# A mixture-of-experts step on one core: one ring of ten weight buffers and a loop body of five expert pairs

## The chip, the core and the metric

The kernel runs on one core of a Trainium2 chip. The metric is the device time of one execution in microseconds (us). Before the change, three runs gave a median of 1271.64 us (1271.21 to 1274.15).

## The reference, cut to what matters

One layer of a hybrid decoder, all in float32, for a prompt of 256 tokens (plus 16 meta tokens) and 8 running sequences with one new token each. The first part (the front) is a latent attention and a pooling mixer, gated and projected back to 1024 columns. The second part is a mixture of 32 experts, 4 of them for each token:

```python
logits = t @ w_router + b_router
top_v, top_i = lax.top_k(logits, TOP_K)          # 4 of 32
gates = jax.nn.softmax(top_v, axis=-1)
...
def expert_block(args):
    xb, ei = args
    gu = xb @ w_gate_up[ei] + b_gate_up[ei]       # 1024 x 2048
    gate = jnp.minimum(gu[:, :D_FF], SWIGLU_LIMIT)
    up = jnp.clip(gu[:, D_FF:], -SWIGLU_LIMIT, SWIGLU_LIMIT)
    act = gate * jax.nn.sigmoid(gate * SWIGLU_ALPHA)
    return ((up + 1.0) * act) @ w_down[ei] + b_down[ei]   # 1024 x 1024
```

Every expert's weights are read once: 32 x (1024 x 2048 + 1024 x 1024) numbers of 4 bytes, 402.7 MB. The result goes through a last RMS norm with `final_norm_g`.

## The kernel before, in words

All of SBUF that the kernel uses is one tensor, `arena`, of 55200 floats in each of 128 partitions; names are ranges of it, and a range can carry several names whose lives don't overlap. Each engine runs its own program in order, with semaphores between them (`wait_ge`, `then_inc`).

**The front** (PE lines 486 to 896) ends in the output projection (`project`, line 766), the norm (`turn_h2`), the router (`logits`), and the choice of experts, about 325 us into the execution. The ring's memory holds the attention's caches and weights during the front.

**The experts** run as 16 pairs, two experts at a time; the matmuls of the one expert write the upper 64 rows of PSUM and those of the other the lower 64. A pair (`pair`, line 911) is on PE: a transpose of the weighted choice (line 918), four groups of gate-up matmuls (line 949; group c reads the chunks 2c and 2c+1), four bias matmuls (line 960) behind group 0, the gather of the next pair's tokens (line 907), the transposes of the hidden rows (line 971), two groups of down matmuls (line 1000; chunks 8 and 9, then 10 and 11), and the sum back into the tokens (lines 1012 and 1016). Each group waits for both of its chunks. Pair 0 is written out (`first`), pairs 1 to 14 are one loop body (line 1022), and pair 15 is written out (`last`).

**A chunk** is 128 x 4096 floats, 2 MB, and one DMA (`load`, line 363, issued at line 365). A pair has 12: 8 of `w_gate_up` and 4 of `w_down`, so there are 192 in all. SP issues them all, in order, each behind a wait for its buffer.

**The buffers**: `slot`, six buffers in a ring, each with a semaphore `slot_free[s]` that PE raises when it is done with the buffer. Chunk c goes to slot c % 6. Three more, `spare` (line 225), take the chunks 6, 7 and 8 of pair 0 and are not used again; because of them the chunks of pair 0 and the first three of pair 1 are issued in an order written out by hand (lines 379 to 396):

```python
load_slots(0, 0, range(4))
...
load(0, 6, spare[0], in_wo[0])
...
load_slots(0, 0, range(4, 6))
load(0, 8, spare[2], in_p)
sp.wait_ge(top_ready, 1)
load(0, 7, spare[1], in_wo[1])
for c in range(3):
    sp.wait_ge(slot_free[c], 2)
    load(1, c, slot[c], in_chunk[c])
load_slots(0, 0, range(9, 12))
load_slots(1, 1, range(3, 2 * NSLOT))
```

**At the end** DVE adds pair 15's part (line 1628) and normalises (line 1665, with `final_g`, which SP loads at line 386), and SP writes the result out.

Of the kernel before, what the change touches and what calls it, by code (L numbers as in the profile page):

```python
# [51 lines left out]
NSLOT = 6  # L52
# [18 lines left out]
def build(nc, a, o):  # L71
    with ExitStack() as ctx:
# [7 lines left out]
        def at(start, n):  # L80
            return arena[:, start:start + n]
# [7 lines left out]

        ring0 = take(NSLOT * SLOT)  # L90
        slot = [at(ring0 + SLOT * c, SLOT) for c in range(NSLOT)]
# [14 lines left out]
        assert cache0 + NBUF * PAGES * (C + R) + NB * C <= ring0 + NSLOT * SLOT  # L106
# [4 lines left out]
        w_p = slot[5].rearrange("p (k n) -> p k n", k=KD)  # L111
# [3 lines left out]
        start = take(NT * D)  # L115
        xn = at(start, NT * D).rearrange("p (t d) -> p t d", t=NT)
        x_in = xn
        vals = xn
        h2 = xn
# [7 lines left out]
        mT = at(start, KD * TQ).rearrange("p (k t) -> p k t", k=KD)  # L127
        start = take(CT * H * NO)
        norm2_start = start
# [6 lines left out]
        w_pool = at(take(G * 256), G * 256).rearrange("p (g n) -> p g n", g=G)  # L136
        start = take(3 * T)
        r_bc = at(start, 2 * T).rearrange("p (k t) -> p k t", k=2)
# [4 lines left out]
        ones = at(take(P), P)  # L143
        vrow = at(take(P), P)[0:VECS, :]
        vecT = at(take(VECS), VECS)
        small = at(take(64), 64)
# [8 lines left out]
        overlay = top[0]  # L155
# [29 lines left out]
        def part(n, rows=P):  # L185
# [9 lines left out]
        y_short = r_bc.rearrange("p k t -> p (k t)")[:, 0:512]  # L195

        top_front = top[0]
        top[0] = overlay
        lg = at(take(NT * NE), NT * NE).rearrange("p (t e) -> p t e", t=NT)
        top8 = at(take(NT * 8), NT * 8).rearrange("p (t e) -> p t e", t=NT)  # L200
        rt = at(hT0 + 3 * D, 4 * NT * NE).rearrange("p (n t e) -> p n t e", n=4, t=NT)
        sel = at(take(NT * NE), NT * NE).rearrange("p (t e) -> p t e", t=NT)
        rank = at(take(QT * NE), QT * NE).rearrange("p (t e) -> p t e", t=QT)
        gates = at(take(NT * NE), NT * NE).rearrange("p (t e) -> p t e", t=NT)
        most = at(take(2), 2)
        most_i = at(take(2), 2).bitcast(I32)
        pick = at(take(QT * P), QT * P).rearrange("p (t u s) -> p t u s", t=QT, u=2)
        pickg = at(take(QT * P), QT * P).rearrange("p (t u s) -> p t u s", t=QT, u=2)
        pickT = at(hT0 + 4 * D, QT * P).rearrange("p (t n) -> p t n", t=QT)
        sample_gate = at(take(NP), NP)  # L210
        xg = at(norm2_start + SLOT, KD * P).rearrange("p (k s) -> p k s", k=KD)
# [4 lines left out]
        gatesT = xn[P - NE:P, 2, 0:NT * P].rearrange("p (t n) -> p t n", t=NT)  # L216
        b_gu = at(take(512), 512)
        pick_bias = at(take(P), P)
# [4 lines left out]

        final_g = at(norm2_start + SLOT + KD * P, D)
        spare = [at(take(SLOT), SLOT), at(norm2_start, SLOT), at(take(SLOT), SLOT)]
        assert norm2_start + SLOT + KD * P + D <= con0 + sum(n for _, n in FRONT)
        top[0] = max(top[0], top_front)

# [13 lines left out]
        in_bias, in_b_down = sem("in_bias"), sem("in_b_down")  # L242
# [32 lines left out]
        pe_gab, gab_exp, sig_ready, pe_y, y_merged = (  # L275
            sem(n) for n in ("pe_gab", "gab_exp", "sig_ready", "pe_y", "y_merged"))
# [7 lines left out]
        slot_free = [sem(f"slot_free{c}") for c in range(NSLOT)]  # L284
# [22 lines left out]
        def _(sp):  # L307
# [32 lines left out]
            for j in range(4):  # L340
                if j == 0:
                    sp.wait_ge(pe_ql, 1)
                    sp.wait_ge(pe_prow, 1)
                    sp.wait_ge(pooled_ready, G)
                    sp.wait_ge(p_sample, G + 1)
                else:
                    sp.wait_ge(pv_done, NB)
                dst = slot[j].rearrange("p (k u n) -> p k u n", k=KD, u=2)
                for u in range(2):
                    col = QKV + PW + u * D + j * 256  # L350
                    sp.dma_start(dst[:, :, u, :], win[:, :, col:col + 256]).then_inc(in_gab[j], 16)
            for n in range(2):
                if n == 1:
                    sp.wait_ge(pe_merge, 6)
                sp.dma_start(slot[4 + n].rearrange("p (k n) -> p k n", k=KD),
                             a["w_out"][0].rearrange("(k p) n -> p k n", p=P)[:, :, 512 * n:512 * n + 512]
                             ).then_inc(in_wo[n], 16)
# [16 lines left out]
            def pair_weights(p, n):  # L374
                load_slots(p, n, range(2 * NSLOT))

            load_slots(0, 0, range(4))
# [21 lines left out]
            with sp.If(count > CAP):  # L401
                with sp.Fori(0, PASSES - 1) as j:
                    with sp.Fori(0, NP) as p:
                        pair_weights(p, j * NP + p + NP)
# [82 lines left out]
        def _(pe):  # L487
# [276 lines left out]
            w_out = [slot[4 + n].rearrange("p (k n) -> p k n", k=KD) for n in range(2)]  # L764
# [15 lines left out]
            for h in range(H):  # L780
# [4 lines left out]
                w = slot[h // 2].rearrange("p (k u n) -> p k u n", k=KD, u=2)  # L785
# [42 lines left out]
                if h % 2:  # L828

                    pe.wait_ge(gab_exp, h + 1)  # L830
                    pe.sem_inc(slot_free[h // 2], 1)
# [42 lines left out]
            pe.sem_inc(slot_free[4], 1)  # L874
# [5 lines left out]
            pe.sem_inc(slot_free[5], 1)  # L880
# [30 lines left out]
            def pair(n, extra, ahead, first=False, last=False):  # L911
# [15 lines left out]
                for c in range(4):  # L927
                    s0 = 2 * (c % 3)
                    w = []
                    for e in range(2):  # L930
                        source = slot[s0 + e]
                        if c in (1, 2):

                            pe.wait_ge(in_chunk[s0 + e], 32 * n + (16 if s0 + e > 2 or first else 0))
                        elif first and c == 3:
                            pe.wait_ge(in_wo[e], 32)
                            source = spare[e]
                        elif first:
                            pe.wait_ge(in_chunk[e], 16)
                        else:  # L940

                            pe.wait_ge(in_chunk[e], 32 * n + 16 * (c // 3))
                        w.append(source.rearrange("p (k b n) -> p k b n", k=2, b=4))

                    order = ([(kk, b) for b in (0, 2, 1, 3) for kk in range(2)] if c == 3 else
                             [(kk, b) for kk in range(2) for b in range(4)])
                    for j, (kk, b) in enumerate(order):
                        for e in range(2):
# [3 lines left out]
                            if j == 7:  # L952
                                m.then_inc(slot_free[s0 + e], 1)
                        if c == 3 and j == 3:
                            m.then_inc(pe_gu, 1)
                    if c == 0:
                        pe.wait_ge(in_bias, 64)
# [16 lines left out]
                for c in range(2):  # L974
                    s0 = 2 + 2 * c
                    pe.wait_ge(hidT_act if c == 0 else hidT_dve, n + 1)
                    if last and c == 1:

                        pe.wait_ge(in_b_down, 16)
# [5 lines left out]
                    w = []  # L985
                    for e in range(2):
                        source = slot[s0 + e]
                        if s0 + e > 2:
                            pe.wait_ge(in_chunk[s0 + e], 32 * n + 32)
                        elif first:  # L990
                            pe.wait_ge(in_p, 32)
                            source = spare[2]
                        else:
                            pe.wait_ge(in_chunk[2], 32 * n + 16)
                        w.append(source.rearrange("p (k u n) -> p k u n", k=4, u=2))
                    order = ([(kk, u) for u in range(2) for kk in range(4)] if c == 1 else
                             [(kk, u) for kk in range(4) for u in range(2)])
                    for j, (kk, u) in enumerate(order):
                        for e in range(2):
# [3 lines left out]
                            if j == 7:  # L1003
                                m.then_inc(slot_free[s0 + e], 1)
# [16 lines left out]
            pair(0, False, True, first=True)  # L1021
            with pe.Fori(1, NP - 1) as p:
                pair(p, False, True)
            pair(NP - 1, False, False, last=True)
            pe.wait_ge(most_ready, 1)
            count = pe.value_load(most_i[0:1, 0:1], min_val=0, max_val=T)
            with pe.If(count > CAP):
                with pe.Fori(0, PASSES - 1) as j:
                    with pe.Fori(0, NP) as p:
                        pair(j * NP + p + NP, True, False)  # L1030

            pe.wait_ge(y_final, 1)
            pe.wait_ge(in_b_down, 16)
# [8 lines left out]
        def _(act):  # L1042
# [148 lines left out]
            def pair(n, extra, ahead, first=False):  # L1191
# [21 lines left out]
                for u in range(2):  # L1213
                    if u == 0:
                        act.wait_ge(pe_down, n + 1)
                    else:
                        act.wait_ge(slot_free[5], 2 * n + 3)
# [32 lines left out]
        def _(dve):  # L1250
# [335 lines left out]
            def pair(p, n, extra, first, ahead):  # L1586
# [8 lines left out]
                for u in range(2):  # L1595
# [3 lines left out]
                    else:  # L1599
                        dve.wait_ge(slot_free[1], 2 * n + 3)  # L1600
# [141 lines left out]
```

## Time and profile before

| what | value |
|---|---|
| median of 3 runs | 1271.64 us (1271.21 to 1274.15) |
| the profiled execution | 1275.13 us |
| its span, first to last instruction | 1273.3 us |
| PE, matmul busy | 1159.5 us, 91% |
| DVE, ACT, POOL busy | 329.1, 157.6, 39.4 us |
| mean granted TensorE clock | 0.979 of 2.4 GHz |
| DMA | 448.64 MB, mean 352 GB/s over the span |

The profile shows one execution. Times of its rows count from the first instruction. A float32 matmul of the program stands in it as two MATMUL records. "idle before <-releaser" names what an engine had waited for. q1 is the DMA queue on which SP's loads run, q8 and q14 are those on which engines fetch their own instructions. The share of a queue is the time of its packets over 16 DMA engines times the stretch.

### The profile page before, as it was taken

The numbers are of one execution on the slowest core, as the hardware profiler recorded it, in microseconds if no ns is written. First come the engines' busy times: TensorE is split into PE (matmuls) and PEld (weight loads), VectorE is DVE, ScalarE is ACT, GpSimd is POOL, SyncE is SP. The second block draws the span as 40 slices with busy tenths as digits, with TensorE's granted clock in tenths as the row PEclk, the third lists the DMA queues.
The fourth block names the chain that finished last, engine by engine and source line by source line (L and its number), as shares of the span: only waits on it lengthen the run. The fifth ranks groups of instructions, "written<-read, shape, count | busy, mean of one in ns | idle before, by whom it ended". The sixth has DMA issues, their size and how long they took to land. (4 is left out here: it accounts for less than half of the span.)

```text
span 1273.3 us, 14579 instructions
## 1 busy us (share of the span) xinstructions
PE 1159.5 (91%) x5969; PEld 549.8 (43%) x5969; DVE 329.1 (26%) x576; ACT 157.6 (12%) x309; POOL 39.4 (3%) x62
## 2 busy tenths in 40 slices
PE   5999999999999988989898989889898989898976
PEld 3767767755444333434243433334333434333321
DVE  2244446544032121212031221212121302112123
ACT  2224322212110000101010100000010101000001
POOL 3051100000000000000000000000000000000000
PEclk9999999999999999999999999999999999999988
DMA  9366470466689999999999999999999999999990
GB/s 325 98 211 238 151 229 35 184 237 243 261 346 404 429 429 428 429 428 428 428 429 429 429 428 429 428 428 428 428 429 428 428 428 428 428 428 428 428 384 36
DMA packets 46794, 448.64 MB, mean 352 GB/s; under 512 B 4514, under 2 KB 14286, under 8 KB 21029
## 3 DMA queue, kind: packets, MB, share of 16 engines
q1 hardware_dynamic: 44645, 428.75, 80.8%
q0 software_dynamic: 1792, 18.88, 3.9%
q10 hardware_dynamic: 328, 0.60, 0.2%
q8 instruction: 21, 0.34, 0.1%
q14 instruction: 8, 0.07, 0.0%
HBM read 446.76 MB, written 1.68 MB: 352 GB/s over the span
## 5 line engine op out<-in xcount | busy, mean ns | idle before, releaser
L949 PE MATMUL ps<-arena 128*64 128x512 f32 x2048 | 470.3, 613 | 68.2 <-DMA arena<-in_w_gate_up 61.0
L949 PEld LDWEIGHTS ps<-arena 128*64 128x64 f32 x2048 | 164.0, 141 | 362.2 <-issue 352.5
L1000 PE MATMUL ps<-arena 128*64 128x512 f32 x1024 | 227.8, 598 | 10.0 <-DMA arena<-in_w_down 5.2
L1044 ACT ACTIVATE arena<-ps 128x512 f32<-128x512 f32 (+11 forms) x177 | 94.7, 555 | 401.1 <-PE ps L1000 219.3
L1601 DVE TENSOR_SCALAR arena<-ps 128x512 f32<-128x512 f32 x32 | 22.1, 692 | 470.8 <-PE ps L949 470.8
L1000 PEld LDWEIGHTS ps<-arena 128*64 128x64 f32 x1024 | 77.6, 137 | 149.7 <-issue 149.2
L1207 ACT ACTIVATE arena<-arena 128x512 f32<-128x512 f32 x32 | 20.2, 630 | 546.8 <-DVE arena L1601 546.8
L1623 DVE SCALAR_TENSOR_TENSOR arena<-arena 72x1024 f32<-72x1024 f32 x16 | 20.5, 1280 | 243.4 <-ACT arena L1044 243.4
L907 PEld LDWEIGHTS ps<-arena 128*128 128x128 f32 x512 | 58.4, 192 | 13.1 <-issue 12.2
L907 PE MATMUL ps<-arena 128*128 128x128 f32 x512 | 61.4, 278 | 0.1
L790 PE MATMUL ps<-arena 128*128 128x264 f32 x256 | 59.6, 387 | 0.0
L790 PEld LDWEIGHTS ps<-arena 128*128 128x128 f32 x256 | 47.6, 190 | 8.2 <-issue 0.6
L1628 DVE TENSOR_TENSOR arena<-arena,ps 128x1024 f32<-128x1024 f32 x32 | 37.6, 1217 | 11.8 <-PE ps L1016 11.8
L1612 DVE TENSOR_TENSOR arena<-arena 128x512 f32<-128x512 f32 x32 | 34.1, 1067 | 1.1
L629 PE MATMUL ps<-arena 128*128 128x128 f32 x256 | 32.6, 275 | 0.6 <-issue 0.6
L1012 PE MATMUL ps<-arena 128*128 128x512 f32 x64 | 31.7, 618 | 0.0
L1016 PE MATMUL ps<-arena 128*128 128x512 f32 x64 | 30.1, 592 | 0.0
L629 PEld LDWEIGHTS ps<-arena 128*128 128x128 f32 x256 | 27.9, 140 | 5.0 <-issue 4.9
L773 PE MATMUL ps<-arena 128*128 128x512 f32 x64 | 28.4, 597 | 0.0
L1476 DVE RECIPROCAL arena<-arena 128x528 f32<-128x528 f32 x8 | 27.6, 3455 | 0.3
L1363 DVE COPY arena<-ps 128x512 f32<-128x512 f32 x32 | 21.5, 688 | 20.6 <-PE ps L629 20.4
L1606 DVE SCALAR_TENSOR_TENSOR arena<-arena 128x512 f32<-128x512 f32 x32 | 22.1, 692 | 1.2
(281 smaller groups left out, 679.3 us busy)
## 6 DMA issues: line engine op xcount, KB each, us to landing
arena<-in_w_gate_up SPq DMA_DIRECT2D x128, 2048.0 KB, 17.1
arena<-in_w_down SPq DMA_DIRECT2D x64, 2048.0 KB, 17.2
arena<-in_w_in SPq DMA_DIRECT2D x8, 1024.0 KB, 9.5
arena<-in_w_out SPq DMA_DIRECT2D x2, 2048.0 KB, 11.7
arena<-in_w_in SPq DMA_DIRECT2D x2, 1088.0 KB, 11.9
arena<-in_w_in SPq DMA_DIRECT2D x1, 2048.0 KB, 22.8
arena<-in_x_prompt SPq DMA_DIRECT2D x3, 512.0 KB
arena<-in_consts SPq DMA_DIRECT2D x1, 1046.5 KB, 7.8
```

The source lines that it names most:

```text
L629: m = nc.tensor.transpose(ps[:, 3 * (s % 2) + k, P * i:P * i + P], key[:, P * k:P * k + P], ident)
L773: m = mm(ps[:, bank, :], mT[:, k, P * t:P * t + P], w_out[n][:, k, :], start=(k == 0), stop=(k == KD - 1))
L790: m = mm(ps[:, 4 + u, 0:TM], w[:, kk, u, P * (h % 2):P * (h % 2) + P], hT[:, kk, META:T], start=(kk == 0), stop=(kk == KD - 1))
L907: m = mm(ps[:, 6 + k // 4, P * (k % 4):P * (k % 4) + P], h2[:, t, P * k:P * k + P], pick[:, t, :, :].rearrange("p u s -> p (u s)"), start= ...
L949: m = mm(ps[SL * e:SL * e + SL, b, :], xg[:, 2 * c + kk, SL * e:SL * e + SL], w[e][:, kk, b, :], start=(c == 0 and kk == 0), stop=(c == 3 ...
L1000: m = mm(ps[SL * e:SL * e + SL, u, :], hidT[:, 4 * c + kk, SL * e:SL * e + SL], w[e][:, kk, u, :], start=(c == 0 and kk == 0), stop=(c == ...
L1012: mm(ps[:, 2 + 2 * t, :], pickT[:, t, :], ye[:, 0:512], start=not last, stop=True, skip_group_check=last)
L1016: m = mm(ps[:, 3 + 2 * t, :], pickT[:, t, :], ye[:, 512:D], start=not last, stop=True, skip_group_check=last)
L1044: return act.activation(out, in_, ACT.Copy)
L1476: link(dve.reciprocal(sig[:, :, :], sig[:, :, :]))
L1612: dve.tensor_tensor(hid[:, at_u].rearrange("p (k q) -> p q k", k=4), *natural, ALU.mult).then_inc(hid_ready, 1)
L1628: dve.tensor_tensor(x[:, t, :], x[:, t, :], ps[:, 2 + 2 * t:4 + 2 * t, :].rearrange("p b n -> p (b n)"), ALU.add).then_inc(y_added, 1)
```

## The change

The ten buffers `slot[0]` to `slot[9]` form one ring for all 192 chunks: chunk i of the whole sequence (i = 12 x pair + c) goes to slot i % 10. Six lie in the old ring's memory (now named `low`, which the front uses as before), three behind `small`, over tensors of the front, and one (`late0`) over the last third of `xn`, `norm2_g`, `w_ukT`, `w_uv` and the router's weights. The smaller tensors of the experts (`sel`, `gates`, `rank`, `pick`, `pickg`, `xg`, `lg`, `b_gu` and others) move to ranges that the front has left. One semaphore, `chunk_free`, counts the chunks that PE is done with, and replaces the six `slot_free`; the end of the front's use of the low buffers is counted by `gab_done` and `wo_done`. Since 12 chunks and 10 slots come round after 60 chunks, the loop body on PE and on SP holds five pairs and runs twice; pair 0 and pairs 11 to 15 are written out. `final_g` is loaded into slot 2 behind the last chunk, no longer in the front. The bias of the down part shares the semaphore `in_bias`. ACT and DVE wait for `chunk_free` where they waited for a `slot_free`; what they compute is unchanged. The loop that runs only when an expert has more than 56 tokens, `If(count > CAP)`, keeps six buffers (`EXTRA`).

```diff
-NSLOT = 6
+NSLOT = 10
+NLOW = 6
...
-        spare = [at(take(SLOT), SLOT), at(norm2_start, SLOT), at(take(SLOT), SLOT)]
+        slot = low[0:4] + [at(spare0 + SLOT * j, SLOT) for j in range(3)] + low[4:6] + [at(late0, SLOT)]
+        final_g = slot[2][:, 0:D]
...
-            def load_slots(p, n, chunks):
-
-                for c in chunks:
-                    s = c % NSLOT
-                    sp.wait_ge(slot_free[s], 2 * n + 1 + c // NSLOT)
-                    load(p, c, slot[s], in_chunk[s])
...
+            def refill(p, r, rounds):
+
+                for c in range(12):
+                    i = 12 * r + c
+                    if i >= NSLOT:
+                        sp.wait_ge(chunk_free, rounds * 60 + i - NSLOT + 2 - i % 2)
+                        load(p, c, slot[i % NSLOT], in_chunk[i % NSLOT])
+
+            for c in range(4):
+                sp.wait_ge(gab_done, c + 1)
+                load(0, c, slot[c], in_chunk[c])
             sp.wait_ge(pe_wo, 2)
...
-            sp.dma_start(b_down, a["b_down"][0]).then_inc(in_b_down, 16)
-            load(0, 6, spare[0], in_wo[0])
+            sp.dma_start(b_down, a["b_down"][0]).then_inc(in_bias, 16)
+            for c in range(4, 7):
+                load(0, c, slot[c], in_chunk[c])
+            for n in range(2):
+                sp.wait_ge(wo_done, n + 1)
+                load(0, 7 + n, slot[7 + n], in_chunk[7 + n])
+            sp.wait_ge(top_ready, 1)
+            load(0, 9, slot[9], in_chunk[9])
+            refill(0, 0, 0)
+            with sp.Fori(0, 2) as g:
+                for r in range(1, 6):
+                    refill(g * 5 + r, r, g)
+            for r in range(1, 6):
+                refill(10 + r, r, 2)
+            sp.wait_ge(chunk_free, 12 * (NP - 1) + 4)
             sp.dma_start(final_g, a["final_norm_g"].rearrange("(a n) -> a n", a=1).to_broadcast([P, D])
                          ).then_inc(in_final, 16)
-            load_slots(0, 0, range(4, 6))
-            load(0, 8, spare[2], in_p)
-            sp.wait_ge(top_ready, 1)
-            load(0, 7, spare[1], in_wo[1])
-            for c in range(3):
-                sp.wait_ge(slot_free[c], 2)
-                load(1, c, slot[c], in_chunk[c])
-            load_slots(0, 0, range(9, 12))
-            load_slots(1, 1, range(3, 2 * NSLOT))
-            with sp.Fori(2, NP) as p:
-                pair_weights(p, p)
...
+            def ring(r, rounds):
+
+                def chunk(c):
+                    i = 12 * r + c
+                    s = i % NSLOT
+                    pe.wait_ge(in_chunk[s], rounds * 96 + 16 * (i // NSLOT + 1))
+                    return slot[s]
+                return chunk
...
                             if j == 7:
-                                m.then_inc(slot_free[s0 + e], 1)
+                                m.then_inc(chunk_free, 1)
...
             gather(1)
-            pair(0, False, True, first=True)
-            with pe.Fori(1, NP - 1) as p:
-                pair(p, False, True)
-            pair(NP - 1, False, False, last=True)
+            pair(0, ring(0, 0), False, True, first=True)
+            with pe.Fori(0, 2) as g:
+                for r in range(1, 6):
+                    pair(g * 5 + r, ring(r, g), False, True)
+            for r in range(1, 6):
+                pair(10 + r, ring(r, 2), False, r < 5, last=r == 5)
```

On SP, the loads of the experts' first chunks stood in this order before, from the biases on. The names in brackets are the semaphores that the load waits for; L365 is a chunk.

```order
L384 DMA arena<-in_b_down 32x1024
L365 DMA arena<-in_w_gate_up 128x4096
L386 DMA arena<-in_final_norm_g 128x1024
L365 DMA arena<-in_w_gate_up 128x4096 [waits slot_free4]
L365 DMA arena<-in_w_gate_up 128x4096 [waits slot_free5]
L365 DMA arena<-in_w_down 128x4096
L365 DMA arena<-in_w_gate_up 128x4096 [waits top_ready]
L365 DMA arena<-in_w_gate_up 128x4096 [waits slot_free0]
L365 DMA arena<-in_w_gate_up 128x4096 [waits slot_free1]
L365 DMA arena<-in_w_gate_up 128x4096 [waits slot_free2]
L365 DMA arena<-in_w_down 128x4096 [waits slot_free3]
L365 DMA arena<-in_w_down 128x4096 [waits slot_free4]
```

The same place now; L372 is a chunk.

```order
L389 DMA arena<-in_b_down 32x1024
L372 DMA arena<-in_w_gate_up 128x4096 x3
L372 DMA arena<-in_w_gate_up 128x4096 [waits wo_done]
L372 DMA arena<-in_w_down 128x4096 [waits wo_done]
L372 DMA arena<-in_w_down 128x4096 [waits top_ready]
L372 DMA arena<-in_w_down 128x4096 [waits chunk_free] x2
L398 UNCONDITIONAL_BRANCH
```

Behind the first four chunks there were five more that wait for nothing of the experts' stage, and there are six now; three chunks are issued together behind the biases where one and the gain were, and the chunks follow each other in the order in which PE reads them.

On PE, this is the end of the loop body before, from the second down group on, and the start of pair 15 behind it.

```order
L1000 MATMUL ps<-arena 64x512 [waits in_chunk5,in_chunk4,hidT_dve]
L1000 MATMUL ps<-arena 64x512 x15
L1012 MATMUL ps<-arena 128x512 [waits hid_ready,ye_ready,pickT_ready]
L1012 MATMUL ps<-arena 128x512
L1016 MATMUL ps<-arena 128x512 [waits ye_ready]
L1016 MATMUL ps<-arena 128x512
L1022 REGISTER_ALU
L1022 COMPARE_AND_BRANCH
L918 MATMUL ps<-arena 128x128 [waits pickg_ready,xg_ready]
```

The end of the first of the five pairs in the loop body now.

```order
L1004 MATMUL ps<-arena 64x512 [waits in_chunk3,in_chunk2,hidT_dve]
L1004 MATMUL ps<-arena 64x512 x15
L1016 MATMUL ps<-arena 128x512 [waits hid_ready,ye_ready,pickT_ready]
L1016 MATMUL ps<-arena 128x512
L1020 MATMUL ps<-arena 128x512 [waits ye_ready]
L1020 MATMUL ps<-arena 128x512
L949 MATMUL ps<-arena 128x128 [waits pickg_ready,xg_ready]
L949 MATMUL ps<-arena 128x128
```

The next pair follows without a branch; the branch back stands behind five such bodies, and was behind each one.

## Rows read from the trace of the kernel before

**Rows 1.** The page, part 1 and 2: busy time, and the span in 40 slices.

```profile
PE 1159.5 (91%) x5969; PEld 549.8 (43%) x5969; DVE 329.1 (26%) x576; ACT 157.6 (12%) x309; POOL 39.4 (3%) x62
...
DMA  9366470466689999999999999999999999999990
GB/s 325 98 211 238 151 229 35 184 237 243 261 346 404 429 429 428 429 428 428 428 429 429 429 428 429 428 428 428 428 429 428 428 428 428 428 428 428 428 384 36
```

**Rows 2.** Waits of PE from 320 us on: us in total, times, longest.

```profile
PE ps L949 <- DMA arena<-in_w_gate_up: 61.0, 29, 2.8
```

**Rows 3.** Timeline of PE: start, us, engine line op, [idle before <-releaser].

```profile
325.64 7.09 PE L949 MATMUL ps<-arena 128*64 128x512 f32 x32
...
359.44 13.96 PE L1000 MATMUL ps<-arena 128*64 128x512 f32 x64 [0.25 <-ACT arena L1044]
...
377.74 7.09 PE L949 MATMUL ps<-arena 128*64 128x512 f32 x32 [0.49 <-DVE arena L1628]
...
429.92 7.09 PE L949 MATMUL ps<-arena 128*64 128x512 f32 x32 [0.49 <-DVE arena L1628]
...
447.80 7.09 PE L949 MATMUL ps<-arena 128*64 128x512 f32 x32 [2.71 <-DMA arena<-in_w_gate_up]
...
1211.28 7.09 PE L949 MATMUL ps<-arena 128*64 128x512 f32 x32 [2.70 <-DMA arena<-in_w_gate_up]
1221.07 8.53 PE L949 MATMUL ps<-arena 128*64 128x512 f32 x32 [2.69 <-DMA arena<-in_w_gate_up]
```

**Rows 4.** DMA queues, 430 to 1200 us: every packet counted is of q1.

```profile
DMA packets 22665, 329.97 MB, mean 429 GB/s; under 512 B 2526, under 2 KB 2526, under 8 KB 2526
...
q1 hardware_dynamic: 22665, 329.97, 100.7%
```

**Rows 5.** Timeline of SP, the queue that issues the weight loads.

```profile
314.35 0.33 SPq L365 DMA_DIRECT2D arena<-in_w_gate_up  x1
...
332.75 0.80 SPq L365 DMA_DIRECT2D arena<-in_w_gate_up  x2
...
366.60 0.33 SPq L365 DMA_DIRECT2D arena<-in_w_gate_up  x1
...
384.83 0.80 SPq L365 DMA_DIRECT2D arena<-in_w_gate_up  x2
```

**Rows 6.** Landing of the two loads issued at 332.75 and 333.18.

```profile
DMA to landing us min/median/max: 7.2/10.1/12.9
```

**Rows 7.** Windows: us, PE, PEld, DVE, ACT, POOL busy (x); clock, DMA share, GB/s.

```profile
360.00:365.00 5.00, 5.00 (x26) 1.59 (x24) 0.00 (x0) 0.19 (x1) 0.00 (x0) 1.00 0.71 298
365.00:370.00 5.00, 5.00 (x26) 1.71 (x24) 0.00 (x0) 0.00 (x0) 0.00 (x0) 1.00 0.49 164
370.00:375.00 5.00, 5.00 (x20) 1.72 (x17) 0.70 (x1) 1.19 (x2) 0.00 (x0) 1.00 0.82 308
375.00:380.00 5.00, 4.50 (x19) 1.86 (x19) 3.69 (x5) 0.38 (x1) 0.00 (x0) 1.00 0.95 403
380.00:385.00 5.00, 5.00 (x28) 1.88 (x28) 0.00 (x0) 0.00 (x0) 0.00 (x0) 1.00 0.90 383
385.00:390.00 5.00, 5.00 (x28) 1.56 (x26) 0.00 (x0) 0.00 (x0) 0.00 (x0) 1.00 0.84 318
```

**Rows 8.** DMA queues, 330 to 430 us: packets, MB, share of 16 engines.

```profile
q8 instruction: 4, 0.07, 0.2%
```

**Rows 9.** DMA queues, 391 to 393 us, one instruction packet.

```profile
q8 instruction: 1, 0.02, 2.8%
```

**Rows 10.** Landing of the two loads issued at 384.83 and 385.26.

```profile
DMA to landing us min/median/max: 7.2/10.3/13.3
```

**Rows 11.** DMA queues, 393 to 430 us.

```profile
q8 instruction: 1, 0.02, 0.2%
```

**Rows 12.** DMA queues, 1214 to 1216 us.

```profile
q8 instruction: 1, 0.02, 3.4%
```

**Rows 13.** Timeline of DVE at the end: first product with the final gain.

```profile
1266.94 1.28 DVE L1665 SCALAR_TENSOR_TENSOR arena<-arena 128x1024 f32<-128x1024 f32 x1
```

More of the change, by code:

```diff
@@ L87, in take @@
             return start
-        ring0 = take(NSLOT * SLOT)
-        slot = [at(ring0 + SLOT * c, SLOT) for c in range(NSLOT)]
+        ring0 = take(NLOW * SLOT)
+        low = [at(ring0 + SLOT * c, SLOT) for c in range(NLOW)]
         w_uk = at(ring0, H * C)[0:NO, :].rearrange("p (h c) -> p h c", h=H)
@@ L110, in build @@
         w_kr = at(base + CT * H * (QK + P), KD * 2 * R).rearrange("p (k n) -> p k n", k=KD)
-        w_p = slot[5].rearrange("p (k n) -> p k n", k=KD)
+        w_p = low[5].rearrange("p (k n) -> p k n", k=KD)
         x = at(take(NT * D), NT * D).rearrange("p (t d) -> p t d", t=NT)
[L115 to L119, printed above, removed]
         hT0 = take(KD * T)
@@ L127, in build @@
         mT = at(start, KD * TQ).rearrange("p (k t) -> p k t", k=KD)
+        start = take(NT * D)
+        xn = at(start, NT * D).rearrange("p (t d) -> p t d", t=NT)
+        x_in = xn
+        vals = xn
+        h2 = xn
+        late0 = start + 2 * D
         start = take(CT * H * NO)
-        norm2_start = start
         norm2_g = at(start, D)
@@ L135, in build @@
         b_rt = at(start + KD * NE, NE)
-        w_pool = at(take(G * 256), G * 256).rearrange("p (g n) -> p g n", g=G)
+        pool0 = take(G * 256)
+        assert pool0 == late0 + SLOT
+        w_pool = at(pool0, G * 256).rearrange("p (g n) -> p g n", g=G)
         start = take(3 * T)
+        bc0 = start
         r_bc = at(start, 2 * T).rearrange("p (k t) -> p k t", k=2)
@@ L143, in build @@
         ones = at(take(P), P)
+        small = at(take(64), 64)
+        spare0 = top[0]
         vrow = at(take(P), P)[0:VECS, :]
         vecT = at(take(VECS), VECS)
-        small = at(take(64), 64)
         small2 = at(take(64), 64)
@@ L282, in build @@
             sem(n) for n in ("pe_logit", "top_ready", "e_top", "sel_ready", "pe_rank", "rank_ready", "most_ready"))
-        slot_free = [sem(f"slot_free{c}") for c in range(NSLOT)]
+        gab_done, wo_done, chunk_free = sem("gab_done"), sem("wo_done"), sem("chunk_free")
         x_zero, sum_kept, sample_added = sem("x_zero"), sem("sum_kept"), sem("sample_added")
@@ L401, in _ @@
             with sp.If(count > CAP):
+                sp.wait_ge(chunk_free, 12 * NP)
                 with sp.Fori(0, PASSES - 1) as j:
                     with sp.Fori(0, NP) as p:
-                        pair_weights(p, j * NP + p + NP)
+                        for c in range(12):
+                            s = EXTRA[c % 6]
+                            sp.wait_ge(chunk_free, (j * NP + p) * 12 + 12 * NP + c - 6 + 2 - c % 2)
+                            load(p, c, slot[s], in_chunk[s])
             for t in range(QT):
@@ L762, in score_head @@
                 mm(ps[:, 1, K0:K0 + LP], qT[:, h, P:2 * P], k[:, 0:LP], start=True, stop=True).then_inc(pe_s, 1)
-            w_out = [slot[4 + n].rearrange("p (k n) -> p k n", k=KD) for n in range(2)]
+            w_out = [low[4 + n].rearrange("p (k n) -> p k n", k=KD) for n in range(2)]
             def project(t, n, bank):
@@ L909, in gather, with uses, extra_ring, chunk @@
                 m.then_inc(pe_gather, 1)
-            def pair(n, extra, ahead, first=False, last=False):
+            def uses(s):
+                return 12 * NP // NSLOT + (s < 12 * NP % NSLOT)
+            def ring(r, rounds):
[5 more added lines that the diff above has]
+                return chunk
+            def extra_ring(m):
+                def chunk(c):
+                    s = EXTRA[c % 6]
+                    pe.wait_ge(in_chunk[s], m * 32 + 16 * (uses(s) + c // 6 + 1))
+                    return slot[s]
+                return chunk
+            def pair(n, chunk, extra, ahead, first=False, last=False):
                 if extra:
@@ L927, in pair @@
                 for c in range(4):
[L928 to L943, printed above, removed]
+                    w = [chunk(2 * c + e).rearrange("p (k b n) -> p k b n", k=2, b=4) for e in range(2)]
                     order = ([(kk, b) for b in (0, 2, 1, 3) for kk in range(2)] if c == 3 else
@@ L984, in pair @@
                                    start=True, stop=False, skip_group_check=True)
[L985 to L995, printed above, removed]
+                    w = [chunk(8 + 2 * c + e).rearrange("p (k u n) -> p k u n", k=4, u=2) for e in range(2)]
                     order = ([(kk, u) for u in range(2) for kk in range(4)] if c == 1 else
@@ L1029, in _ @@
                     with pe.Fori(0, NP) as p:
-                        pair(j * NP + p + NP, True, False)
+                        pair(j * NP + p + NP, extra_ring(j * NP + p), True, False)
             pe.wait_ge(y_final, 1)
-            pe.wait_ge(in_b_down, 16)
             for u in range(2):
```

71 lines of the change are left out of this document (34 added, 37 removed).

## The prediction

> **What bounds the kernel now.** First the page: PE is busy 91% of the span, but the DMA line stands at 9 from the thirteenth slice to the end, and the rate beside it doesn't move from 428 or 429 GB/s [rows 1]. So there are two candidates for the experts' stage, PE and the weight stream. The waits decide: from 320 us on PE waits 61.0 us for gate-up chunks, 29 times, never more than 2.8 us [rows 2]. The timeline then gives both rates. With all weights there, a pair takes PE 429.92 - 377.74 = 52.18 us [rows 3]. From pair 2 to pair 15 the third gate-up group, which both times starts on a landed chunk, comes 1211.28 - 447.80 = 763.48 us later, and 156 chunks lie between [rows 3]: 4.894 us a chunk, 58.7 us a pair. The stream sets the end and PE has 6.5 us to spare in each pair. From 430 to 1200 us the queues of the 16 DMA engines are full, 100.7% [rows 4]. There more buffers are worth nothing, since no transfer can go faster. What counts is how many chunks are left when the stream starts for good, and what it loses after that.
>
> It starts at 332.75 us, when PE has read pair 0's first chunks [rows 5]. 9 of 192 chunks are there by then, 183 are left. The first of them lands 7.2 us after its issue [rows 6], at 339.95. The chunk that releases pair 15's last gate-up group is the 179th. Without a loss it would land at 339.95 + 178 x 4.894 = 1211.1, but the group starts at 1221.07 [rows 3]: 10.0 us are lost. The DMA shares of 360 to 390 us say where: 0.71, 0.49, 0.82, 0.95, 0.90 and 0.84, which is 1.29 x 5 = 6.4 us of idle stream [rows 7]. Its cause is in SP's timeline: with six slots full, the next load must wait until PE has read the first down group, and is issued at 366.60; the ones behind it at 373.43 and 384.83 [rows 5]. By pair 2 the stream has fallen behind PE and the idling ends by itself. The other 3.6 us I put down to instruction fetches, below.
>
> **The change, part by part.**
>
> *One more chunk ahead.* Ten chunks are there when PE frees the first, not nine. The tenth waits for the router as one did before (314.35 [rows 5]), and is needed only in the down part of pair 0, at 359.44 [rows 3]. All others are issued earlier or at the same events. So 182 are left, and pair 15's release is the 178th: 339.95 + 177 x 4.894 = 1206.2. Worth 4.9 us.
>
> *Ten slots while PE is ahead.* PE frees chunks in twos from 332.7 us; in pair 0 eight are free by about 354.5, two more at 366.6, two more at 373.4. The stream starts at about 333.5 and takes 9.8 us for two, so it wants its ninth and tenth place at 333.5 + 39.2 = 372.7 us, and they are free since 366.6; the next at 382.5, free since 373.4; the next at 392, free since 384.8. It never waits. The 6.4 us go. Both terms are in one number: 1206.2 in place of 1221.07, 14.9 us less, which contains the 3.6 us as well and has now to be charged with fetches anew.
>
> *The longer program.* While PE executes new code, it fetches its own instructions over the same DMA engines: 4 packets of 16 KB in 100 us of pairs 0 to 2, two for each pair [rows 8], and none in the 770 us of the loop, whose body stays in its memory [rows 4]. What does one cost the stream? A packet lies on a single engine and takes it 2.8% of 16 engines x 2 us, 0.90 us [rows 9]. A chunk has landed only when all engines are through with it. The two loads issued at 384.83 and 385.26 land at 392.0 and 398.6 [rows 5, 10], 6.6 us apart for 4.9, with a fetch between [rows 9]: 1.6 late. In the first pair of loads it is 6.1 for 4.9, 1.2 late [rows 6]. Mean 1.4. But they don't add up. From 398.6, ten more chunks would be through at 447.5, and PE starts on the tenth at 447.80 [rows 3], 0.3 late though another packet was fetched [rows 11]. And between 1211.28 and 1221.07, which is 9.79 us or two chunks to the last digit [rows 3], a third packet [rows 12] cost nothing. On one engine each would have added its 0.90 at least. So at least three engines have served these three.
>
> Now the loop body is five pairs of some ten packets, and pairs 11 to 15 are written out. If nothing that is branched back to is kept, pairs 0 to 15 fetch about 2 x 16 = 32, say 35 with what is loaded again at the branch. Spread over 16 engines, the fullest gets 3, and 3 x 1.4 = 4.2 us is my value. Its ends: 35 x 0.90 / 16 = 2.0 us when only the mean counts, and 35 x 1.4 = 49 us all on one engine, which the three packets above speak against. If five bodies were kept, 22 packets, 2 for the fullest, 2.8 us.
>
> The Trainium skill (Runtime: NRT & Kernel Launch, section Instruction fetch mechanics) gives PE's instruction memory as 128 KiB, filled in blocks of 16 KiB in sequence, and says that a taken branch to a place outside it waits for a DMA. The packets of 16 KB and the loop without any agree with it; by its figure ten blocks don't fit, an estimate that asks for the 4.2 and not the 2.8.
>
> *The stop at the branch back*, once, before pair 6. At the start of a pair the gate-up groups have 6.5 us to spare, which hides a stop of that length altogether. A longer one delays only PE while SP's loads go on: the start of a pair comes 52.2 - 22 = 30 us behind that of its predecessor's last gate-up group (three groups of 7.09 [rows 3] and the bias make the 22), in which six chunks land; four are read by then and two held, so the stream has 8 x 4.9 = 39 us before it runs dry. I cost it at nothing. The bound above: a stop of over 39 us puts its excess on the end.
>
> *Edits with one answer.* SP's loads are issued while many others are outstanding, so its own longer program is hidden by the queue; q14's packets are half as large and fewer. `final_g` follows the last chunk (a quarter of a chunk, 1.2 us), lands at about 1210.4 + 4 x 4.9 + 1.2 = 1231, and is wanted at 1266.94 - 10.7 = 1256.2 [rows 13]. The load that leaves the front lay on idle engines. DVE and ACT wait for a count that rises with the same matmul. Moved tensors have the same shapes.
>
> *Sum.* The release comes at 1206.2 + 4.2 = 1210.4 in place of 1221.07: 10.7 us less. Behind it nothing is changed: 1275.13 - 1221.07 = 54.1 us in both. The profiled execution becomes 1264.4; it stood 3.5 us over the median of its runs, so the median goes from 1271.6 to 1260.9.
>
> **The rivals.**
>
> *Few engines serve the fetches* (the other side). For: two thirds of the code is now fetched in a full stream, and three packets are a small sample. Against: they fell on three engines. With k engines the fullest gets 35 / k, and the gain is gone when 35 x 1.4 / k = 14.9, so from k = 3 down it is slower. With three: 16.8 - 14.9, about 2 us slower, 1273.5; with two 24.5, so 1281. Between, with 4 to 7 engines, 12.6 to 7.0 us: 2 to 8 us faster, 1269.3 to 1263.8.
>
> *The idle stretch stays.* Were the stream held by something else between 360 and 390 us than by slots, the 6.4 us would stay: 14.9 - 6.4 - 4.2 = 4.3 us faster, 1267.3. For it: after 366.60 each restart takes some 2 us of its own. Against it: every idle stretch ends with an issue that PE had released.
>
> *PE becomes the bound.* From 325.64, fifteen pairs of 52.18 and 22 us to the fourth group give 1130 us, 80 before the stream's 1210. A stop would have to exceed 39 us first. The time would rise without a limit, but I see nothing that stops PE so long.
>
> **How the numbers follow.** Forecast (8 to 16 engines share the fetches, 1257 to 1264): 0.66. 4 to 7 engines: 0.12. Idle stays: 0.08. Three or fewer engines, or a long stop: 0.12. Something in the moved front, either way: 0.02. The range reaches from no charge for fetches at all, 1271.6 - 14.9 = 1256.7, to four engines, 1269.3: 1256.5 to 1269.5. About 0.3% (3.8 us) is what a measurement can tell from no change: faster is everything below 1267.8, which is the forecast, most of the 4 to 7 engines and most of the idle case, 0.81; same 0.07; slower 0.12.
>
> **What would show it.** Right: DMA share 1.00 from 335 us on with no gap at 360 to 390; SP's first load of the new ring at 332.75; PE's first wait for a chunk in pair 4 or later, not in pair 2; 4.89 us a chunk; pair 15's last gate-up group at about 1210; q8 packets all along, two for each pair, where there were none. Wrong: gaps in the DMA share after 340 us; more than 4.95 us a chunk over the loop, which would be fetches piling up on few engines; PE standing still before pair 6 for more than 10 us; a first pair that starts later than 325.6.

## The result

| kernel | median of the timed executions | the profiled one | its last gate-up group starts |
|---|---|---|---|
| before | 1271.64 us (7 runs, 1270.62 to 1274.37) | 1275.13 | 1221.07 |
| changed | 1268.04 us (7 runs, 1265.29 to 1269.57) | 1268.04 | 1214.06 |

The changed kernel takes 0.9964 of the time of before, 95% interval 0.9950 to 0.9978: 2.8 to 6.4 us less, 4.6 in the middle. Timed once more against 17 runs of before it was 0.9952 (0.9936 to 0.9968), 6.1 us less. I had forecast 10.7 us less. The measured median lies in the stated range of 1256.5 to 1269.5 us and moved the way that was forecast, but by less than half of the forecast size.

The page of the changed kernel, parts 2 and 3, for [rows 1]; in part 3 the columns are packets, MB, and share of 16 engines.

```profile
DMA  9356461467699999999999999999999999999980
GB/s 317 108 209 238 156 223 44 170 237 304 244 428 429 428 427 425 429 426 429 428 428 425 428 428 430 425 428 426 430 426 429 426 429 426 429 429 428 426 358 36
...
q1 hardware_dynamic: 44645, 428.75, 81.4%
...
q8 instruction: 49, 0.80, 0.3%
```

The stream is full from the twelfth slice on and not only from the fourteenth. q8 has 49 packets in the whole execution; before it had 21. Where the idle stretch of [rows 7] was, the windows of the changed kernel show none (us, busy time of PE, PEld, DVE, ACT, POOL, then clock, DMA share, GB/s):

```profile
360.00:375.00 15.00, 15.00 (x67) 5.22 (x64) 1.05 (x1) 1.20 (x2) 0.00 (x0) 1.00 1.01 427
375.00:390.00 15.00, 14.51 (x68) 5.24 (x68) 3.34 (x5) 0.39 (x1) 0.00 (x0) 1.00 1.01 430
```

The timelines of SP and of PE, for [rows 5] and [rows 3]. In PE's, 656.13 is the start of pair 6:

```profile
332.43 0.81 SPq L372 DMA_DIRECT2D arena<-in_w_down  x2
```

```profile
553.53 6.82 PE L964 MATMUL ps<-arena 128*64 128x512 f32 x20 [4.27 <-DMA arena<-in_w_gate_up]
...
656.13 0.41 PE L949 MATMUL ps<-arena 128*128 128x128 f32 x2 [3.78 <-issue]
...
1202.73 8.79 PE L964 MATMUL ps<-arena 128*64 128x512 f32 x32 [2.70 <-DMA arena<-in_w_gate_up]
1214.06 8.51 PE L964 MATMUL ps<-arena 128*64 128x512 f32 x32 [2.54 <-DMA arena<-in_w_gate_up]
```

The stream starts 0.3 us earlier than before, at 332.43. PE's first wait of some length for gate-up chunks is in pair 4, at 553.53. At 656.13 PE stands still for 3.78 us with nothing that it waits for in the program: this is the branch back before pair 6. The pair's last gate-up group, at 680.77, still had to wait 0.54 us for its chunks, so the stop cost nothing. And the last gate-up group of pair 15 starts at 1214.06 where I had 1210.4. Its predecessor started 11.33 us earlier, for two chunks that take 9.79.

The queues from 430 to 1200 us, for [rows 4]:

```profile
DMA packets 22605, 329.33 MB, mean 428 GB/s; under 512 B 2504, under 2 KB 2504, under 8 KB 2504
...
q1 hardware_dynamic: 22575, 328.85, 100.4%
q8 instruction: 28, 0.46, 0.2%
```

28 instruction packets where there were none; the rate falls from 429 to 428 GB/s. From 330 to 1214 us they are 33, near the 35 of the sum.

### The profile page after: what moved, and what is told of

The parts are those of the page before. It is cut to its first block and busy times, and to the rows that moved or that the text cites. A ratio compares the mean times of both kernels' runs of the same rounds, so it can differ in the third digit from the quotient of the medians.

```text
span 1266.2 us, 14447 instructions
## 1 busy us (share of the span) xinstructions
PE 1160.3 (92%) x5969; PEld 544.3 (43%) x5969; DVE 329.0 (26%) x576; ACT 157.8 (12%) x309; POOL 39.5 (3%) x62
## 5 line engine op out<-in xcount | busy, mean ns | idle before, releaser
L964 PEld LDWEIGHTS ps<-arena 128*64 128x64 f32 x2048 | 159.8, 141 | 358.9 <-issue 352.8
L1004 PEld LDWEIGHTS ps<-arena 128*64 128x64 f32 x1024 | 76.4, 137 | 147.8 <-issue 141.4
```

The costliest lines, as they stand in the source:

```text
L964: m = mm(ps[SL * e:SL * e + SL, b, :], xg[:, 2 * c + kk, SL * e:SL * e + SL], w[e][:, kk, b, :], start=(c == 0 and kk == 0), stop=(c == 3 ...
L1004: m = mm(ps[SL * e:SL * e + SL, u, :], hidT[:, 4 * c + kk, SL * e:SL * e + SL], w[e][:, kk, u, :], start=(c == 0 and kk == 0), stop=(c == ...
```

## The experiments

**1. Only PE's program grows.** The kernel before, with a loop body of seven pairs.

```diff
-            with pe.Fori(1, NP - 1) as p:
-                pair(p, False, True)
+            with pe.Fori(0, 2) as g:
+                for r in range(1, 8):
+                    pair(g * 7 + r, False, True)
```

> The kernel before with its six slots and three extra buffers, but with seven pairs in PE's loop body (run twice) in place of one: only PE's program grows. Theory A (PE's own instruction packets all go to 8 of the 16 DMA engines and hold up the slowest): about 28 more packets of 16 KB, 3 to 4 more on the fullest engine at 1.4 us each, so 4 to 6 us slower than before, about 1277; in the trace DMA share near 0.5 for some 4 to 6 us at the end of the weights. Rival B (spread over all 16): 2 more on the fullest, 2.8 us slower, 1274.4, and the share falls from 1 to 0 within 3 us. Rival C (fetches cost nothing, the missing gain lies elsewhere): 1271.6.

Measured: 1278.21 us against 1273.22 of before on the same chip, ratio 1.0046 (1.0032 to 1.0061), 4.1 to 7.8 us slower; the profiled executions are only 2.8 to 3.5 us apart (1277.93 against 1274.46 to 1275.13). The queues of this kernel from 430 to 1200 us, and then its windows at the end of the weights:

```profile
q8 instruction: 28, 0.46, 0.2%
```

```profile
1236.00:1238.00 2.00, 2.00 (x6) 0.49 (x4) 0.48 (x1) 0.00 (x0) 0.00 (x0) 0.50 0.98 418
1238.00:1240.00 2.00, 2.00 (x8) 0.63 (x6) 0.00 (x0) 0.00 (x0) 0.00 (x0) 0.69 0.64 270
1240.00:1242.00 2.00, 2.00 (x12) 0.72 (x10) 0.00 (x0) 0.00 (x0) 0.00 (x0) 1.00 0.48 205
1242.00:1244.00 2.00, 2.00 (x12) 0.57 (x8) 0.00 (x0) 0.00 (x0) 0.00 (x0) 1.00 0.21 90
```

The kernel before, at its own end of the weights:

```profile
1234.00:1236.00 2.00, 2.00 (x8) 0.57 (x6) 0.25 (x1) 0.00 (x0) 0.00 (x0) 0.56 1.06 451
1236.00:1238.00 2.00, 2.00 (x8) 0.63 (x6) 0.00 (x0) 0.00 (x0) 0.00 (x0) 0.58 0.87 369
1238.00:1240.00 2.00, 2.00 (x12) 0.65 (x10) 0.00 (x0) 0.00 (x0) 0.00 (x0) 1.00 0.14 57
```

In the last column but one, the share of before falls from 0.87 to 0.14 in one step: the 16 engines end almost together. With the long program it stays at 0.48 for two microseconds, which is 7.7 of 16 engines. Half of the engines are through with all weights some 4 us before the other half. The changed kernel has the same step (1228 to 1230 us: 0.59, in which the small packets of the final gain are counted too):

```profile
1226.00:1228.00 2.00, 2.00 (x10) 0.85 (x11) 0.69 (x1) 0.00 (x0) 0.00 (x0) 0.80 0.64 270
1228.00:1230.00 2.00, 2.00 (x6) 0.49 (x4) 0.00 (x0) 0.00 (x0) 0.00 (x0) 0.50 0.59 254
1230.00:1232.00 2.00, 2.00 (x10) 0.68 (x8) 0.00 (x0) 0.00 (x0) 0.00 (x0) 0.84 0.42 176
```

So the packets are spread over 8 engines, not 16. The landings in the traces say it without the shares. In a trace a chunk's semaphore is raised 16 times, as it would be by 16 engines that finish on their own. For the chunk that releases the last gate-up group of the changed kernel, the first rise is at 1205.89 us. Seven rises lie within 0.6 us, one comes 2.4 us behind the first (its engine falls back when one of the 8 KB packets of q14 is served, at 351.70 and at 1184.47), seven come 6.0 to 6.2 us behind it, and the last comes 8.0 us behind it, at 1213.93. Followed through the whole stream, the slowest engine falls back only at every eighth instruction packet and keeps its distance in between:

| instruction packets since the stream's start | 1 | 9 | 17 | 25 | 33 |
|---|---|---|---|---|---|
| the last of them starts at, us | 339.49 | 546.49 | 733.43 | 960.18 | 1206.42 |
| the slowest engine is behind the fastest by, us | 2.0 | 3.4 | 4.9 | 6.5 | 8.0 |

The packets go to eight engines in turn, and each puts its engine some 1.5 us back (1.4 to 1.6), although it takes only 1.0 to 1.1 us itself. 33 packets are four for each of the eight and a fifth for one. That is also why the last gate-up group starts 11.33 us behind its predecessor: the fifth packet of that engine falls between them. The second and third profile of the changed kernel show the same, 8.0 and 8.2 us. In the kernel before, the 16 landings of the same chunk lie 2.3 us apart.

With the long program they lie 5.4 us apart, 3.1 more than before. But packets aren't all that this edit costs. Its last gate-up group starts at 1224.75, 3.7 us behind that of [rows 3], though in this execution the experts' stage began 0.9 us earlier (324.78 for 325.64). With six places the stream doesn't bear the stop at the branch back: PE stands still for 3.89 us until 786.10, the DMA share falls to 0.88 from 795 to 800 us, and even the fastest engine loses 1.6 us there. The changed kernel with its ten places has a share of 0.98 or more in the 40 us from its stop. So the time of this run alone doesn't part 8 engines from 16 (2.8 us slower); the landings do.

**2. A longer body that stays.** Two pairs in the loop of the kernel before, seven times.

> The kernel before with two pairs in PE's loop body, seven times: a longer program and a doubled body, but one that should stay in PE's instruction memory. Theory A (what costs is the packets in the stream): two packets more at most, no change beyond 1.5 us, about 1273.5. Rival F (a body of several pairs costs by itself, as with seven pairs): 2 us or more slower.

Measured: 1273.84 us against 1273.89, ratio 0.9999 (0.9989 to 1.0009), with 2 packets from 430 to 1200 us. A body of two pairs costs nothing by itself, to within 1.4 us. What costs is a body that PE has to fetch again.

**3. The ring kept, most of the packets taken away.** The changed kernel with a ring of nine places and a tenth buffer that only chunk 9 of pair 0 uses. 12 chunks and 9 places come round after three pairs. Pairs 0, 1, 14 and 15 are written out, the loop runs four times.

```diff
+                        freed = i - NSLOT if i < NSLOT + NRING else i - NRING
+                        sp.wait_ge(chunk_free, rounds * (12 * BODY) + freed + 2 - freed % 2)
+                        s = (i - NSLOT) % NRING
+                        load(p, c, slot[s], in_chunk[s])
...
+            pair(1, ring(1, 0), False, True)
+            with pe.Fori(0, LOOPS) as g:
+                for r in range(2, 2 + BODY):
+                    pair(g * BODY + r, ring(r, g), False, True)
```

> The changed kernel with a ring of nine and one buffer used once, so that ten chunks are still there at the start, but a loop body of three pairs (four times; pairs 0, 1, 14, 15 written out). It should stay in PE's instruction memory: about 14 to 16 packets in the stream in place of 33. Theory A: fullest of 8 engines has 2 in place of 4 or 5, so 3 to 4.5 us faster than the changed kernel, 1264. Rival B: 1 in place of 3, also faster, by 2 to 3 us. Rival C (the missing gain is not fetches): 1268, no change. If three bodies don't fit, packets stay at 30 or more and the time at 1268.

Measured: 1264.77 us, 0.9929 of before (0.9912 to 0.9946), with 8 packets from 430 to 1200 us instead of 28, and 13 instead of 33 from 330 us to the last gate-up group. It was run again beside the changed kernel, on one chip and against the same runs of before (1273.89):

> The changed kernel again, for more timed executions on the chip that also times nine and one: its executions fall in two groups 3 us apart as those of before do, so compared group with group it should be 6 us faster than before, 1268.4 and 1265.5 against 1274.2 and 1271.3.

> Nine and one again, on the same chip as the changed kernel: 3 to 4 us faster than it (two against five instruction packets on the fullest engine), about 1264.5, and some 8.5 us faster than before.

Measured: changed kernel 1267.90 us, 0.9952 (0.9936 to 0.9968); nine and one 1262.77 us, 0.9913 (0.9897 to 0.9929), 9 to 13 us faster than before and 5.1 between the medians of the two, more than the 3 to 4 that I had expected. Its last gate-up group starts at 1212.14 in the first profile and at 1209.46 in the second:

```profile
1199.65 8.72 PE L969 MATMUL ps<-arena 128*64 128x512 f32 x32 [2.71 <-DMA arena<-in_w_gate_up]
1209.46 7.09 PE L969 MATMUL ps<-arena 128*64 128x512 f32 x32 [1.09 <-DMA arena<-in_w_gate_up]
```

The groups are two chunk times apart again, 9.81 us. The first profile is later because its experts' stage began later, its first gate-up group at 328.02 us and not at 325.46. The 16 landings of the releasing chunk lie 3.5 and 3.3 us apart, for 8.0 of the changed kernel: 13 packets are two on the fullest engine. So three packets fewer on that engine are worth 4.5 to 4.8 us, and this is the fastest kernel of the study.

**4. Fewer places, fewer packets.** The same construction with eight places and two extra buffers, and a body of two pairs.

> A ring of eight and two buffers used once, ten chunks at the start, a loop body of two pairs (six times; pairs 0, 1, 14, 15 written out). Compared with nine and one: two instruction packets fewer in the stream (11), but a first idle stretch of the stream of some 3 us near 373 to 385 us, since chunks 18 and 20 wait for chunks 10 and 12 to be read. My sum: 2 us slower than nine and one at most, 1265 to 1267, still faster than the changed kernel. If the packets don't matter, it must be about 3 us slower than the changed kernel, 1271.

Measured: 1266.03 us against 1273.70, ratio 0.9949 (0.9936 to 0.9963), 6 packets from 430 to 1200 us. The idle stretch is there, DMA share 0.86 from 370 to 375 us, 0.88 and 0.92 from 380 to 390, 1.7 us together:

```profile
370.00:375.00 5.00, 5.00 (x17) 1.87 (x14) 1.28 (x1) 0.60 (x1) 0.00 (x0) 1.00 0.86 321
380.00:385.00 5.00, 5.00 (x28) 1.50 (x26) 0.00 (x0) 0.00 (x0) 0.00 (x0) 1.00 0.88 341
385.00:390.00 5.00, 5.00 (x26) 1.58 (x24) 0.00 (x0) 0.00 (x0) 0.00 (x0) 1.00 0.92 374
```

Its median lies between the changed kernel and nine and one, as expected, but its interval overlaps that of the changed kernel. Had the packets not mattered, I had expected 1271 us (1269.7 with the 1.7 us of idle stream that were found and not the 3 expected), and the interval, 1265.5 to 1269.0, lies below both.

**5. The tenth chunk alone.** The changed kernel, with chunk 9 held back.

```diff
             sp.wait_ge(top_ready, 1)
+            sp.wait_ge(chunk_free, 2)
             load(0, 9, slot[9], in_chunk[9])
```

> The changed kernel with chunk 9 held back until PE has read the first two chunks, so nine are there when the stream starts: undoes the first term alone. My sum says 4.9 us slower than the changed kernel, 1273. Rival: the tenth chunk is worth nothing because the stream would have caught up anyway: 1268.

Measured: 1272.87 us (12 runs), 1.0003 of before (0.9993 to 1.0013), so with the changed kernel's two ratios, 0.9964 and 0.9952, the chunk is worth 0.39 to 0.51%, 5.0 to 6.5 us. In the profiles the last gate-up group starts at 1218.79 instead of 1214.06, 4.73 us later. The term was 4.9. The 16 landings lie 8.0 us apart as in the changed kernel, so this edit left the packets as they were.

**6. The depth alone.** The changed kernel, in which chunks from the seventeenth on wait for the chunk six places before.

```diff
-                        sp.wait_ge(chunk_free, rounds * 60 + i - NSLOT + 2 - i % 2)
+                        need = i - NSLOT if i < 16 else i - 6
+                        sp.wait_ge(chunk_free, rounds * 60 + need + 2 - i % 2)
```

> The changed kernel, ten chunks at the start, but every load from chunk 16 on waits until the chunk six places before it has been read: undoes the depth of the ring while PE is ahead. My sum: the load of chunk 16 waits until 373.4 us and the stream idles 11 us there and 1 to 2 us at the next, so 12 to 13 us slower than the changed kernel, 1280. Rival: depth is worth nothing: 1268. PE's instruction packets stay as in the changed kernel.

Measured: 1278.35 us, 1.0050 of before (1.0036 to 1.0065), which is 11 to 12 us slower than the changed kernel by its two ratios. Its windows:

```profile
360.00:365.00 5.00, 5.00 (x27) 1.59 (x24) 0.00 (x0) 0.00 (x0) 0.00 (x0) 1.00 0.69 288
365.00:370.00 5.00, 5.00 (x26) 1.71 (x24) 0.00 (x0) 0.51 (x1) 0.00 (x0) 1.00 0.00 0
370.00:375.00 5.00, 5.00 (x19) 1.77 (x16) 1.22 (x1) 0.69 (x2) 0.00 (x0) 1.00 0.22 52
375.00:380.00 5.00, 4.50 (x20) 1.92 (x20) 3.18 (x5) 0.38 (x1) 0.00 (x0) 1.00 0.99 419
380.00:385.00 5.00, 5.00 (x29) 1.69 (x24) 0.00 (x0) 0.00 (x0) 0.00 (x0) 1.00 0.86 367
```

That is 0.31 + 1.00 + 0.78 + 0.01 + 0.14 = 2.24 times 5, 11.2 us of idle stream, and the last gate-up group starts 1224.96 - 1214.06 = 10.9 us later. Idle stream appears at the end nearly one for one. It was 11, not the 12 to 13 that I had expected: the fastest engine lands the releasing chunk 12.3 us later (1218.21 for 1205.89), but the slowest only 10.9, because an engine that is behind catches up while the others have nothing to do.

**7. Three more profiles**, for the 3.5 us by which the profiled execution of before stood over its median.

> The kernel before, unchanged, for a second profile. Its 24 timed executions so far lie in two groups, about 1271.2 and about 1274.3, and the profiled one (1275.13) is of the upper. Theory D: what differs lies behind the last weight chunk, in the matmuls that fall on a stretch of TensorE at 1.2 GHz, up to 3 us. Rival E: it lies in the stream (another idle stretch or another late engine), so the last gate-up group starts up to 3 us earlier in an execution of the lower group.

> The kernel before once more, for a third profile: as for the second. If all three are of one group, the question stays open.

> The changed kernel, unchanged, for a second profile: about 1268; pair 15's last gate-up group within 1 us of 1214, and again half of the DMA engines done some 6 us ahead of the others.

Measured: 1274.53, 1274.46 and 1268.53 us, with the last gate-up group at 1220.91, 1220.47 and 1214.40. All three are of the upper of two groups 3 us apart, into which the executions fall, so this alone left the question open. The profile of experiment 2 helped: it was taken at 1271.30 us, in the lower group, of a kernel that takes the same time as before. First that kernel, then the kernel before in its second and third profile, from the last gate-up group on:

```profile
1219.72 7.09 PE L949 MATMUL ps<-arena 128*64 128x512 f32 x32 [2.71 <-DMA arena<-in_w_gate_up]
...
1230.65 7.09 PE L1000 MATMUL ps<-arena 128*64 128x512 f32 x32
```

```profile
1220.91 7.09 PE L949 MATMUL ps<-arena 128*64 128x512 f32 x32 [1.22 <-DMA arena<-in_w_gate_up]
...
1232.29 8.21 PE L1000 MATMUL ps<-arena 128*64 128x512 f32 x32
```

```profile
1220.47 8.46 PE L949 MATMUL ps<-arena 128*64 128x512 f32 x32 [2.70 <-DMA arena<-in_w_gate_up]
...
1232.79 8.79 PE L1000 MATMUL ps<-arena 128*64 128x512 f32 x32
```

In the upper group one or two of the groups behind the last chunk take 8.2 to 8.8 us in place of 7.09, in stretches in which TensorE was granted 1.2 and not 2.4 GHz (the mean granted clock is 0.65 of 2.4 from 1230 to 1234 us in the second profile and 0.51 from 1234 to 1237 in the third, and 1.00 from 1219 to 1256 in the profile of the lower group). From the start of the last gate-up group to the end there are 51.6 us in the lower one, and 53.6 and 54.0 in the two others. This makes 2.0 to 2.4 of the 3 us; the last gate-up group is 0.8 to 1.2 us earlier as well. That this is what parts the two groups rests on one profile of the lower; it isn't shown.

## Why the prediction missed

**What bounds the kernel** held: in every profile PE's last gate-up group waits for the stream, and the 11.2 us of idle stream that experiment 6 put in came out as 10.9 at the end.

**One more chunk**, 4.9 us: 4.73 in the profile. **Ten places**: the idle stretch of 6.4 us is gone, so the rival in which it stays is ruled out, and its opposite, experiment 6, costs what it idles. **The stop at the branch back**: it exists, 3.78 us, and is hidden. The Trainium skill (Runtime: NRT & Kernel Launch, section Instruction fetch mechanics) had this step right: the body of five pairs isn't kept, PE fetches 28 packets where it fetched none, and stops once at the branch. But the same section says that a taken branch waits for a DMA as soon as its target isn't in a window of two pages; here bodies of two and three pairs, four and six packets of code, were branched back to without a stop and, after their first pass, without packets.

**The step that failed is the spread of the instruction packets**, "spread over 16 engines, the fullest gets 3, and 3 x 1.4 = 4.2 us is my value". They go to 8 engines, and the fullest gets 5. From the stream's start at 332.43 the last gate-up group should come at 332.43 + 7.2 + 177 x 4.894 = 1205.9; it came at 1214.06, 8.2 us late in place of 4.2. The landings account for it: the fastest engine is through with the releasing chunk at 1205.89, the slowest 8.0 us behind, which is five packets of 1.5 us and the 0.5 by which the engines differ without any, and PE starts 0.1 us after that. So the price of 1.4 was nearly right and the number of packets on one engine was not. That the three packets in the trace of before lay on three engines was true, and had to be so for 8 as for 16: packets that go to the engines in turn always lie on three engines when there are three. The 3.6 us that I put down to fetches in the trace of before were too much as well: at the release there, the slowest engine is only 2.3 us behind the fastest, and the first load of the stream, before any packet, already has 0.5 of it. The forecast case had 8 to 16 engines in it, 1257 to 1264 us, and I took 16 for the number.

**The second miss is the step from the profiled execution to the median**, "it stood 3.5 us over the median of its runs, so the median goes from 1271.6 to 1260.9". The 3.5 us weren't a constant of the profiler. Executions of both kernels fall in two groups 3 us apart. The profiled one of before was of the upper group, and the median of three was a value of the lower. Of the first seven timed executions of the changed kernel five lay in the upper group (1268.0 to 1269.6), so its median did too. Profile against profile the change is worth 7.1 us, second profile against the two others of before 5.9 to 6.0, and by the two ratios 4.6 and 6.1. So of the 10.7 us about 4 were lost to the packets, and 1 to 2.5 to the step to the median, which I put down to its change of group.

The rivals: three or fewer engines, ruled out (33 packets on three would have been 15 us). The case of 4 to 7 engines gave 2 to 8 us, in which the measured time falls, though not for its reason; with 8 engines, the border of my forecast, the fullest gets 5, so 14.9 - 5 x 1.4 = 7.9 us, which is nearer to the 7.1 of the profiles than my number. PE as the bound, by a stop of over 39 us, is ruled out by the 3.78.

## What to carry to other kernels

When a core streams weights at the limit of its DMA, look at what else uses the same engines: a chunk lands with its slowest engine, so a few packets that always fall on some of the engines cost many times their bytes. Three packets in a trace can't tell how many engines serve them; the landing times of one chunk, 16 of them, can. Deepen a ring only as far as the loop body, which must come round with it, stays in the engine's instruction memory: here nine places and three pairs beat ten places and five pairs by 3 to 5 us, and an extra buffer used once gave back the tenth chunk. And when executions fall in two groups, compare a profile only with executions of its own group; its distance from the median is no constant to be carried over.

## What the runs showed of the hardware that I hadn't expected

PE's instruction packets of 16 KB occupy only 8 of the 16 DMA engines, in turn: the DMA share stands at 0.48 when the other eight have run out of weights, and the slowest engine falls back at the 1st, 9th, 17th, 25th and 33rd packet. Each packet puts its engine some 1.5 us back in a full stream, by the landings of the changed kernel, and the distance stays until the stream idles. A loop body of three pairs (8 packets from 430 to 1200 us) isn't fetched again, one of five pairs is (28). Where the body was fetched again, its branch back stopped PE for 3.4 to 3.9 us, in six profiles of bodies of five and seven pairs. At the end of the weights of the changed kernel seven of the engines with instruction packets were some 6 us behind the fastest one, and the eighth 8 us.
